# A two-block transformer kernel: last projections, attention and output projection joined into one stage, first scores between projections, and finer waits

### What is the reference?

```python
def hier_moe(h, wg, bg, we, be, w_gate, w_up, w_down):
    ...
    p_group = jax.nn.softmax((t @ wg + bg).astype(F32), axis=-1)
    p_top_g, g_idx = lax.top_k(p_group, 1)
    e_logits = (jnp.einsum('td,gde->tge', t, we) + be).astype(F32)
    ...

def mlstm_pool_output(u, h, mnorm_w, pool_w, pool_scale, w_out):
    ...
    return jnp.concatenate([y_m, y_p], -1).astype(u.dtype) @ w_out

def window_attention_mixer(hx, hc, w_in, sink, w_out, need_ctx):
    qx, kx, vx, zx = split_attn(hx @ w_in)
    qc, kc, vc, zc = split_attn(hc @ w_in)
    cos, sin = axial_rope(hx.shape[1])
    qx, kx = apply_rope(qx, cos, sin), apply_rope(kx, cos, sin)
    ox = window_attention(qx, kx, vx, kc, vc, sink)
    yx = (ox * jax.nn.silu(zx)) @ w_out
```

### What was edited?

Three stages, `in3`, `att` and `out3`, become one (`last_pe`, `last_act`, `last_dve`): the two barriers between them are gone, and semaphores that the engines raise anyway take their place. The first pair of scores is made between two of the last gate projections, in banks 6 and 7, and ScalarE takes its exponentials ahead of the last Silu. The following steps use banks 0 and 1, or 2 and 3, in turn. Of the output projection, the first two tiles are made in parts within the attention's last steps, each block after a wait for its own `oz_done`; the bank numbers of the output tiles are turned by two. In the router stage the products of the first half of the tokens wait block by block, and TensorE and ScalarE mark the stage before the rest of the head. The mixed output products wait block by block in their first tile, and no more in the later ones.

```diff
         def tile_bank(i):
+            if i >= P13 + 20:
+                return bank[(i + 2) % NB]
...
         def out_mixed_pe(pe, m, r):
...
-                pe.wait_ge(ym_done, 8 * m.hf + 8)
                 for k in range(8):
+                    if r == 0 and j == 0:
+                        pe.wait_ge(ym_done, 8 * m.hf + k + 1)
...
         def router_pe(pe):
             head = head_pe(pe)
-            for k in range(DT):
-                pe.wait_ge(hmod, 3 * DT + k + 1)
             for t in range(TT):
                 for k in range(DT):
+                    if t == 0:
+                        pe.wait_ge(hmod, 3 * DT + k + 1)
...
             mm.then_inc(lane_mm, 1)
+            stage_mark(pe)
             for _ in head:
                 pass
...
             nc.scalar.activation(r3, r3, ACT.Exp).then_inc(rt_e, 1)
+            stage_mark(act)
             head = head_act(act)
...
                 for j in range(4):
+                    if n == 4 and j == 1:
+                        pe.wait_ge(rope_done, 3)
+                        pe.wait_ge(masks_in, 48)
+                        scores_pe(pe, 0)
                     proj_tile(pe, c, j, h_x, T, j == 3)
...
             for n in range(8):
+                if n == 7:
+                    exps_act(act, 0)
                 b = next_tile(act)
                 nc.scalar.activation(az[:, n, :], b[:, 0:T], ACT.Silu).then_inc(proj_out, 1)
...
+        def score_banks(w):
+            first = 6 if w == 0 else 2 * ((w + 1) % 2)
+            return bank[first], bank[first + 1]
...
+        def out_part_pe(pe, j, ks):
+            i = P13 + 20 + j
+            for k in ks:
+                pe.wait_ge(oz_done, k + 1)
+                mm = nc.tensor.matmul(tile_bank(i)[:, 0:T], slot_k(AT_CO, k, j * P, (j + 1) * P), az[:, k, :], start=(k == 0), stop=(k == DT - 1))
+            if DT - 1 in ks:
+                mm.then_inc(proj_mm, 1)
+                projected[0] += 1
...
         def att_pe(pe):
-            for w in range(NW + 3):
+            pe.wait_ge(rope_done, 10)
+            for w in range(1, NW + 3):
                 if w < NW:
...
+                    pe.wait_ge(proj_out, P13 + (18 if w == 1 else 20))
+                    if w >= 3:
                         pe.wait_ge(p_exp, 2 * (w - 1))
+                    scores_pe(pe, w)
+                if w == NW:
+                    pe.wait_ge(p_exp, 2 * (NW - 1))
+                    chunk_wait(pe, AT_CO)
+                    out_part_pe(pe, 0, range(5))
                 if 0 <= w - 2 < NW:
...
+                    turn_pe(pe, w - 2)
+                if w == NW + 2:
+                    out_part_pe(pe, 0, range(5, 7))
                 if w >= 3:
...
+                    values_pe(pe, w - 3)
+            out_part_pe(pe, 1, range(7))
+            out_part_pe(pe, 0, (7,))
+            out_part_pe(pe, 1, (7,))
...
         def att_dve(dve, chain):
...
+            maxima_dve(dve, chain, 0)
+            weights_dve(dve, chain, 0)
+            dve.wait_ge(proj_out, P13 + 20)
+            for w in range(1, NW + 1):
...
-               (mix_pe, mix_act, mix_dve), (in3_pe, in3_act, in3_dve), (att_pe, att_act, att_dve), (out3_pe, out3_act, out3_dve)]
+               (mix_pe, mix_act, mix_dve), (last_pe, last_act, last_dve)]
...
-                stage_end(act, "act")
+                stage_end(act, "act", marked=f is router_act)
...
-                stage_end(pe, "pe", marked=f is moe_pe)
+                stage_end(pe, "pe", marked=f in (router_pe, moe_pe))
```

More of the change, by code:

```diff
@@ L3271, in att_act @@
         def att_act(act, chain):
[L3272 removed]
+            for w in range(1, NW + 2):
                 if w < NW:
[L3274 to L3281 removed]
+                    exps_act(act, w)
@@ L3290, in att_dve, with weights_dve @@
+        def weights_dve(dve, chain, v):
+            L, V = chain.link, nc.vector
+            for a in range(2):
+                u = 2 * v + a
+                dve.wait_ge(p_exp, u + 1)
+                L(V.tensor_tensor(arec[:, u:u + 1], asum[:, u:u + 1], asink[:, u:u + 1], ALU.add))
+                L(V.reciprocal(arec[:, u:u + 1], arec[:, u:u + 1]))
+                V.tensor_scalar(pr[:, v % NPB, a, :], pr[:, v % NPB, a, :], arec[:, u:u + 1], None, ALU.mult).then_inc(p_done, 1)
         def att_dve(dve, chain):
-            L, V = chain.link, nc.vector
```

122 lines of the change are left out of this document (65 added, 57 removed).

### What does the profiler show before the change?

The page is one execution under the profiler, slowest core; times in us unless marked ns, Lnnn a source line. Parts: engine busy times, 40 slices in busy tenths (PEclk is TensorE's granted clock), DMA queues, the critical chain, the costliest instruction groups (busy, mean ns, idle before and its releaser), DMA issues.

```text
span 1621.2 us, 22208 instructions
## 1 busy us (share of the span) xinstructions
PE 1519.4 (94%) x9391; PEld 1056.9 (65%) x9391; DVE 489.6 (30%) x1242; ACT 341.8 (21%) x699; POOL 4.1 (0%) x8
## 2 busy tenths in 40 slices
PE   6999999999899989988899999999999999999897
PEld 3655689888775544635366665458676776888666
DVE  2200076433234421222123000027452241022571
ACT  2311151211122211122110000023222222021571
POOL 0000000000000000000000000000000000000000
PEclk8999999999889999999999999999999999999999
DMA  9989722222368999999999999972222423323100
GB/s 375 418 348 367 283 108 79 104 104 95 119 253 343 417 420 406 415 388 374 419 377 413 420 415 397 409 305 96 100 104 104 156 104 110 150 104 116 53 1 26
DMA packets 54161, 397.07 MB, mean 245 GB/s; under 512 B 6343, under 2 KB 13672, under 8 KB 16296
## 3 DMA queue, kind: packets, MB, share of 16 engines
q1 hardware_dynamic: 40384, 341.85, 52.4%
q10 hardware_dynamic: 13096, 51.64, 8.1%
q0 software_dynamic: 576, 2.10, 0.3%
HBM read 389.80 MB, written 5.77 MB: 244 GB/s over the span
## 4 chain that ended last, share of the span: by engine, by line
PE 84%; DMA 8%; DVE 3%; ACT 3%; issue 1%; SPq 1%; ACTq 0%; DVEq 0%; PEldq 0%; PEld 0%
PE bank L695 17%; PE bank L1443 13%; PE bank L1458 8%; PE bank L2457 8%; PE bank L2474 4%; PE bank L1581 4%; PE bank L1573 3%; DMA ring<-in_moe_w_up 3%; PE bank L529 3%; PE bank L2443 2%; DMA ring<-in_moe_w_gate 2%; DMA work<-in_ada_w 2%; PE bank L726 2%; PE bank L1149 2%; PE bank L1163 2%
## 5 line engine op out<-in xcount | busy, mean ns | idle before, releaser
L695 PE MATMUL bank<-H,ring 128*128 128x256 f32 (+1 forms) x960 | 245.1, 412 | 1.0 <-ACTq L295 0.7
L695 PEld LDWEIGHTS bank<-H,ring 128*128 128x128 f32 x960 | 181.4, 191 | 52.8 <-issue 28.8
L2457 PE MATMUL bank<-ring,work 128*32 128x512 f32 (+1 forms) x712 | 149.0, 634 | 22.7 <-DMA ring<-in_moe_w_gate 8.0
L1443 PE MATMUL bank<-H,work 128*128 128x256 f32 x512 | 117.8, 389 | 0.0
L1443 PE MATMUL bank<-H,ring 128*128 128x256 f32 x512 | 116.4, 388 | 0.0
L1443 PEld LDWEIGHTS bank<-H,work 128*128 128x128 f32 x512 | 98.5, 195 | 19.3 <-issue 5.9
L2457 PE MATMUL bank<-work 128*32 128x512 f32 (+1 forms) x312 | 109.2, 636 | 0.8 <-DMA work<-in_moe_w_up 0.8
L1443 PEld LDWEIGHTS bank<-H,ring 128*128 128x128 f32 x512 | 99.5, 195 | 14.1
L2457 PEld LDWEIGHTS bank<-ring,work 128*32 128x32 f32 (+1 forms) x712 | 40.1, 123 | 97.3 <-issue 71.4
L1458 PE MATMUL bank<-ring,H 128*128 128x512 f32 x192 | 83.4, 593 | 0.0
L2474 PE MATMUL bank<-ring,work 128*32 128x512 f32 (+1 forms) x312 | 69.1, 596 | 0.7 <-issue 0.7
(11 more groups left out here) (446 smaller groups left out, 1991.8 us busy)
## 6 DMA issues: line engine op xcount, KB each, us to landing
ring<-in_moe_w_gate SPq DMA_DIRECT2D x46, 1024.0 KB, 12.3
ring<-in_moe_w_up SPq DMA_DIRECT2D x43, 1024.0 KB, 12.1
ring<-in_moe_w_down SPq DMA_DIRECT2D x39, 1024.0 KB, 13.1
work<-in_ab_w_in ACTq DMA_DIRECT2D x28, 1024.0 KB, 10.3
ring<-in_ab_w_in SPq DMA_DIRECT2D x14, 2048.0 KB, 7.4
work<-in_moe_w_down SPq DMA_DIRECT2D x25, 1024.0 KB, 14.7
work<-in_ada_w SPq DMA_DIRECT2D x12, 2048.0 KB, 15.7
ring<-in_w_in SPq DMA_DIRECT2D x12, 2048.0 KB, 9.9
```

Source lines behind the costliest of these rows:

```text
L695: mm = nc.tensor.matmul(tile_bank(i)[:, 0:n], weight(c, k, j * P, (j + 1) * P), rhs(k), start=(k == 0), stop=(k == kt - 1))
L1443: mm = nc.tensor.matmul(b[:, j * T:(j + 1) * T], w_k(m, n, k, at, at + P), H[:, k, m.s], start=(k == 0), stop=(k == DT - 1), skip_group_ch ...
L2457: mm = nc.tensor.matmul(bank[b][rows, :], gath[:, k, rows], half_slot[(load_at[n + half] + e) % NHALF][:, (k % 4) * 512:(k % 4 + 1) * 512] ...
```

### What were the times without the change?

| | us |
|---|---|
| median of 3 runs | 1622.16 |
| lowest and highest run | 1619.38, 1626.41 |
| the profiled execution, its own time | 1622.96 |
| span of the profiled execution | 1621.2 |
| TensorE busy | 1519.4 |
| VectorE busy | 489.6 |
| ScalarE busy | 341.8 |

### What was predicted before the run?

TensorE, busy 94% of the span, was taken as the bound, with gains only where it idles or runs at the low clock. Terms 2.9 + 2.0 + 1.8 + 1.5 + 2.7 + 2.1 = 13.0 us off 1622.96 gave 1610.0, range 1605.5 to 1616.

### Did it help?

Change in run time: -0.73%.

| | before | after |
|---|---|---|
| first set: median (lowest to highest) | 1622.16 (1619.38 to 1626.41) | 1609.81 (1608.63 to 1614.23) |
| ratio, 95% interval | | 0.9927 (0.9905 to 0.9949) |
| second set, another time: median | 1624.29 | 1610.75 |
| ratio, 95% interval | | 0.9923 (0.9905 to 0.9940) |
| the profiled execution, span | 1622.96, 1621.2 | 1608.63, 1606.8 |

The change makes the kernel 12.4 us faster by the medians of the first set; the forecast was 1610.0. The profiled executions differ by 14.3 us. To see where these went, I mark the same six events in each trace and take the time between them.

What follows compares the result with a forecast made beforehand.

Steps and rivals of the forecast that it cites:

- A: Router products: starting block by block, TensorE ends them 2.9 us earlier; range 1.6 to about 6.
- the low end: Router: the clock returns no earlier although work is 2.9 us ahead, so 1.3 us are lost and 1.6 remain.
- B: Before the first expert gather: early stage marks cut TensorE's 3.0 us wait to about 1.0, saving 2.0 us.
- C: First expert gather: after the shorter wait the clock should not fall, saving 1.8 us; range 0 to 1.8.
- Rival 3: Expert stage: loads, not freed slots, set it, so only the earlier list counts; 9.2 us less, 1613.8; chance 0.07.
- D: Mixed output products: the first four blocks fill TensorE's wait for VectorE's copies, saving 1.5 us, or 1.1.
- E: Attention's start: early scores and exponentials bring the second transposes 7.4 us after the projections, saving 2.7 us; low end 0.1.
- Rival 4: ScalarE's table loads cost more than 1.28 us each: 4.1 us back, 1614.1; chance 0.03.
- F: Attention's end: early output blocks fill TensorE's waits of 1.52 and 0.57 us, saving 2.1 us, or 1.4.
- Rival 2: Router: the clock stays up after the shorter wait; 16 us less, 1607; chance 0.08.
- Rival 1: The clock takes part of the gain (A 1.6, B 1.5, C 0): 9.4 us less, 1613.6; chance 0.17.
- Rival 5: Slower: the clock does not return during the router's transposes; up to 45 us added, 1655; chance 0.03.

Runs made afterwards that it cites:

- last stages apart: The changed kernel with the last projections, attention and output projection as three stages again, first scores and output tiles back behind them; median 1615.17 us.
- the fill: The changed kernel plus sixteen unread identity products on TensorE in its wait ahead of the router products: 1606.12 us; with two early score pairs as well, 1606.44.
- one wait, mixed: The changed kernel with the mixed output products waiting for all eight blocks ahead of each tile again; median 1612.55 us.
- one wait, router: The changed kernel with the router products waiting once for all eight blocks of H again; median 1616.12 us.

### Why was the prediction right, point by point?

- **A, 2.9 forecast.** The products begin at 435.81 and end at 442.6, against 436.5 and 443.5 forecast; all but 0.1 of the difference is the 0.8 us by which this execution was early ahead of any change. Over the executions the part is worth 3.1. What lies under it is less tidy than the sum. The clock returned only 0.5 us earlier after the spread, so the condition of the low end nearly held, and the gate columns lost 1.0 us to it. The second low stretch, which the sum did not have, cost 1.5 us in the profiled execution of before and came in that of after not at all; without it this pair gives 1.7, near the low end of 1.6. So the step was right for the products, but that the term came out near 2.9 in this pair is luck; like beside like, the kernels with and without the finer waits differ by 2.7.
- **B, 2.0 forecast, 3.2 measured** (3.04 of idle time and the overlap). The step that was off is the price of TensorE's value load and branch. I took VectorE's 1.0 us from the earlier trace rows; none of it shows on TensorE, where the gather follows the head with no idle time.
- **C, 1.8 forecast.** The gather takes 1.7 us less, and with the drain of 0.2, which I had counted at nothing, B and C come to 4.7 together. (The two rows that the forecast set side by side, 5.47 and 3.84, give 1.6.) The reason that I gave was poor, though: "a wait of 2.36 us in the attention brought no slow work", but with the last stages apart the same wait did. C holds because there is no wait left.
- **Passage through the expert stage.** Rival 3 falls: a first expert product 11.7 us later made the whole 11.5 us longer. The forecast had the first loads end 1.8 us before that product. In the kernel after no idle stretch is left between them (share 0.78 from 486 to 488 us), so whether the stage would follow a still earlier TensorE, without an earlier list of experts, no run shows.
- **D, 1.5 forecast:** 1.8 by the trace of the kernel with it undone. As with B, the time from start to start has more in it than the idle time (1.55).
- **E, 2.7 forecast, 2.4 measured.** The second transposes came 7.8 us after the projections' end, forecast 7.4. ScalarE's row was worked out 0.3 us too short: its last load starts 1.9 us after the projections' end and not 1.6 after it. TensorE is idle for 0.57 us ahead of the fourth scores, under the 1 us at which I would have been wrong.
- **Rival 4 (dearer loads) falls.** Between a load (1.28 us) and the exponential behind it lies 0.01 us, as in the earlier trace rows. The drain of about 1.38 us that the Trainium skill, page "ScalarE: Activation LUTs", section "What ACT_TABLE_LOAD costs", adds is not seen here.
- **F, 2.1 forecast:** 1.8 by the traces of before and after, 1.97 with F alone undone.
- **Rivals 1, 2 and 5 (the clock).** Rival 2 did not happen: the clock fell in the router. Rival 1 was there in A alone, where the gate columns lost 1.0 us; B and C lost nothing to it. Rival 5 did not happen: the low stretch of the router was 13.7 us long before and after (435.9 to 449.6 and 434.6 to 448.2 us). With one wait at the mixed products, the clock was back before the transposes of the router ended: 0.57 from 444 to 446 us and 1.00 for the gate columns (3.62 us), with only transposes since 443.03. In the kernel before it was back at about 449.6 us, with only transposes since 446.24 and the gate columns still to come. In the kernel after it came back 2.1 us into the gate columns. The Trainium skill, page "TensorE: Matmul & The Clock Gate", Part 4, which has transposes not count as busy in the same way, is not borne out by the first two.

The terms add up to 13.9 us (3.2 + 4.7 + 1.8 + 4.2), against 13.0 forecast. The medians say 12.4 and 13.5. That the first median lies within 0.2 us of 1610.0 is in part luck: the sum was taken off an execution that lay 0.8 above its kernel's median, and 1.5 of the 13.9 is the low stretch that comes and goes.

### What carries over to other kernels?

An edit of two or three microseconds is judged by the time between two fixed events in the trace, not by the time of the whole: here the parts that no edit touched differed by more. Where a stage streams weights through slots, look at who frees the first slots: TensorE's start set the whole stage, though the transfers were its limit. That holds while the transfers stand idle for want of a slot, and after the change they hardly do. And an early mark for a barrier, ahead of work that no one waits for, hides the branch behind it as well as the wait.

### What did the hardware show?

The granted clock is not the same from one execution of the same program to the next. The kernel after, in its second profile, took 5.41 us for 16 instructions of the context's values (L2988, ahead of the last projections) that took 3.72 in the first:

```profile
1420.48 3.72 PE L2988 MATMUL bank<-ring,H 128*128 128x256 f32 x16
```

```profile
1420.46 5.41 PE L2988 MATMUL bank<-ring,H 128*128 128x256 f32 x16
```

In both, a wait of 1.08 us for ScalarE ended 2.5 us ahead of it. Five of the fourteen profiles have this low stretch (the 121.7 to 121.8 in the table). The first head piece, behind a wait of 0.99 us, has its own (5.2 to 5.4 us against 3.72) in seven of fourteen, four of them kernels with the router of the kernel after, which in both of its own profiles has it not. What decides it was not found. The router's low stretch was about 13.7 us in ten of the twelve profiles without the fill, about 10 in "one wait, mixed", whose router is that of the kernel after, and about 17 in "one wait, router". With work in the wait it was 3.4 us, and even then the clock fell once during that work and once behind the router products.
